# Entry norms of block 2: three squares summed by TensorE, five added on POOL; the first gated pair of the convolution feed-forward multiplied on VectorE

**Profiler page.** The page is one execution under the profiler, slowest core; times in us unless marked ns, Lnnn a source line. Parts: engine busy times, 40 slices in busy tenths (PEclk is TensorE's granted clock), DMA queues, the critical chain, the costliest instruction groups (busy, mean ns, idle before and its releaser), DMA issues.

```text
span 2112.7 us, 39969 instructions
## 1 busy us (share of the span) xinstructions
PE 2088.3 (99%) x17510; PEld 2011.1 (95%) x17510; DVE 1475.6 (70%) x1746; ACT 1108.4 (52%) x1360; POOL 128.7 (6%) x114
## 2 busy tenths in 40 slices
PE   8999999999999999999999999999999999999998
PEld 8999999999999999999999899999999989999998
DVE  5556856655655576765558998667777999766776
ACT  5444365534544446454444566656555385755555
POOL 0001000100100000010000000001000000001000
PEclk9999999999999999999999999999999999999999
DMA  7555544555465554366655544445654554454552
GB/s 269 183 189 175 174 143 160 188 191 199 161 214 197 190 172 146 112 217 209 218 180 167 171 145 150 143 160 200 210 193 145 165 176 144 140 172 158 195 185 100
DMA packets 286863, 369.90 MB, mean 175 GB/s; under 512 B 10290, under 2 KB 259298, under 8 KB 286562
## 3 DMA queue, kind: packets, MB, share of 16 engines
q1 hardware_dynamic: 281426, 361.54, 51.5%
q10 hardware_dynamic: 5264, 5.82, 0.9%
HBM read 365.50 MB, written 1.05 MB: 173 GB/s over the span
## 4 chain that ended last, share of the span: by engine, by line
PE 83%; DVE 12%; ACT 3%; issue 1%; DMA 0%; POOL 0%; SPq 0%; DVEq 0%; ACTq 0%
PE ps L637 24%; PE ps L639 24%; PE ps L638 24%; DVE wlo L1919 4%; DVE sq L2561 3%; ACT whi L1347 1%; PE ps L768 1%; PE ps L770 1%; PE ps L772 1%; PE ps L686 1%; PE ps L724 1%; PE ps L726 1%; PE ps L725 1%; PE ps L919 0%; PE ps L1124 0%
## 5 line engine op out<-in xcount | busy, mean ns | idle before, releaser
L637 PE MATMUL ps<-hhi,whi 128*128 128x256 f32 x3792 | 1071.5, 283 | 11.7 <-DVE hlo L1925 4.8
L1919 DVE TENSOR_TENSOR wlo<-raw,whi 128x2048 fp32r<-128x2048 f32 (+1 forms) x345 | 779.3, 2259 | 391.0 <-ACT whi L1347 391.0
L639 PE MATMUL ps<-hhi,wlo 128*128 128x256 f32 x3792 | 1052.3, 277 | 0.0
L638 PE MATMUL ps<-hlo,whi 128*128 128x256 f32 x3792 | 1052.2, 277 | 0.0
L1347 ACT ACTIVATE whi<-raw 128x2048 fp32r<-128x2048 f32 (+1 forms) x347 | 653.0, 1886 | 638.2 <-PE ps L639 547.2
L637 PEld LDWEIGHTS ps<-hhi,whi 128*128 128x128 f32 x3792 | 712.9, 188 | 26.6 <-issue 8.9
L638 PEld LDWEIGHTS ps<-hlo,whi 128*128 128x128 f32 x3792 | 712.2, 188 | 4.1 <-issue 3.3
L639 PEld LDWEIGHTS ps<-hhi,wlo 128*128 128x128 f32 x3792 | 713.7, 188 | 0.3
L637 PE MATMUL ps<-hidhi,whi 128*128 128x256 f32 x880 | 243.4, 277 | 0.6 <-DVE hidlo L2345 0.6
L639 PE MATMUL ps<-hidhi,wlo 128*128 128x256 f32 x880 | 243.2, 276 | 0.0
L638 PE MATMUL ps<-hidlo,whi 128*128 128x256 f32 x880 | 243.1, 276 | 0.0
(11 more groups left out here) (308 smaller groups left out, 2163.1 us busy)
## 6 DMA issues: line engine op xcount, KB each, us to landing
raw<-in_ffn_w_up SPq DMA_DIRECT2D x88, 1024.0 KB, 5.1
raw<-in_w_in SPq DMA_DIRECT2D x68, 1024.0 KB, 5.1
raw<-in_ffn_w_down SPq DMA_DIRECT2D x66, 1024.0 KB, 4.8
raw<-in_ffn_w_gate SPq DMA_DIRECT2D x43, 1024.0 KB, 5.2
raw<-in_w_gate SPq DMA_DIRECT2D x32, 1024.0 KB, 5.4
raw<-in_w_branch SPq DMA_DIRECT2D x16, 1024.0 KB, 4.9
raw<-in_nsa_cmp_w SPq DMA_DIRECT2D x8, 1024.0 KB, 5.4
raw<-in_w_out SPq DMA_DIRECT2D x6, 1024.0 KB, 4.9
```

Of the source, the lines that this page charges most:

```text
L637: pe.matmul(o, w_hi, m_hi, start=start, stop=False, skip_group_check=True)
L638: pe.matmul(o, w_hi, m_lo, start=False, stop=False, skip_group_check=True)
L639: return pe.matmul(o, w_lo, m_hi, start=False, stop=stop, skip_group_check=True)
L1919: dve.tensor_tensor(wlo[:, slot, 0:n], raw[:, slot, 0:n], whi[:, slot, 0:n].bitcast(F32), ALU.subtract) \
```

**Old kernel.**

- time, median of 3: 2119.44 us (2117.42 to 2119.73)
- profiled execution: time, span: 2114.63 us, 2112.7 us
- TensorE matmul busy, share of the span: 2088.3 us, 99%
- VectorE, ScalarE, POOL busy: 1475.6, 1108.4, 128.7 us
- granted TensorE clock, mean: 0.998
- chain that ended last, by engine: PE 83%, DVE 12%, ACT 3%
- POOL's add of one square (128x256), as in block 1: 738 ns
- VectorE's 128x512 product or subtraction in SBUF, its weight subtraction: 0.69 us, 2.29 us
- from one 128x256 matmul's start to the next, near 50 us and near 1430 us: 0.113 us
- the same near 125 us and near 1440 us: 0.118 us

**Computes.**

```python
def rms_norm_2(x, g):
    xf = x.astype(jnp.float32)
    y = xf * lax.rsqrt(jnp.mean(xf * xf, axis=-1, keepdims=True) + NORM_EPS)
    return (y * g.astype(jnp.float32)).astype(x.dtype)

def second_block(x, ...):
    for l in range(DEPTH):
        h = rms_norm_2(x, norm_mix_pre[l])
        ...
        x = x + rms_norm_2(mix, norm_mix_post[l])
        hf = rms_norm_2(x, norm_ffn_pre[l])
        u = causal_depthwise_conv(hf @ ffn_w_up[l], ffn_conv_w[l], ffn_conv_b[l])
        gate, val = jnp.split(u, 2, axis=-1)
        f = (jax.nn.gelu(gate, approximate=True) * val) @ ffn_w_down[l]
        x = x + rms_norm_2(f, norm_ffn_post[l])
    return x
```

**Modification.** In the three pre norms TensorE sums the squares of chunks 0, 1 and 2 as before. POOL adds those of chunks 3 to 7 into ssum (four adds), and TensorE sums ssum once, as the last of the group. ScalarE's waits for free buffers and the counts of the semaphores follow. In the convolution feed-forward VectorE multiplies the first gated pair, which POOL did, and VectorE's split of the unit in slot 0 moves from behind the reciprocal to behind the two takes from PSUM. The first feed-forward of block 1 gets the six unread transposes at pair 2 as well as at pair 7.

```diff
@@ -101,8 +101,11 @@
 BLK_STEPS = 8
 SC_STEPS, SC_DEN = 4, 7
 COL_NORMS = ("final", "post", "pre", "post", "pre", "post", "pre", "post")
-COL_SQUARES = {"final": KC, "post": KC // 2, "pre": KC}
-COL_SUMS = {"final": KC, "post": 1, "pre": KC}
+PRE_ALONE = 3
+PRE_ADDS = KC - PRE_ALONE - 1
+COL_SQUARES = {"final": KC, "post": KC // 2, "pre": PRE_ALONE}
+COL_SUMS = {"final": KC, "post": 1, "pre": PRE_ALONE + 1}
+PLAIN_NORMS = 3 * DEPTH - 1
 POST_STEPS = KC + 2
 
 
@@ -119,6 +122,11 @@
 def pre_event(m):
 
     return 2 + 2 * m
+
+
+def pre_adds_before(m):
+
+    return PLAIN_NORMS * (KC - 1) + m * PRE_ADDS
 
 
 def steps_before(e):
@@ -701,7 +709,15 @@
 
             def pre_sums(e, k):
 
-                column_sums(e, k, sq, k % 4, k == 0, k == KC - 1).then_inc(col_sum, 1)
+                column_sums(e, k, sq, k, k == 0, False).then_inc(col_sum, 1)
+
+            def pre_rest(m):
+
+                pe.wait_ge(ssum_step, pre_adds_before(m + 1))
+                for t in range(TT):
+                    last = pe.matmul(bank(2, t, 1), ssum[:, t * P:(t + 1) * P], ones[:, 0:1], start=False, stop=True,
+                                     skip_group_check=True)
+                last.then_inc(col_sum, 1)
 
             def final_sums(k):
 
@@ -793,7 +809,7 @@
                         pe.wait_ge(first_kept, 1)
                     if f == 0 and p == PAR_PAIR + 2:
                         pe.wait_ge(par_ready, len(PAR_TILES))
-                    if p == {0: PAR_PAIR + 2, 2: 3}.get(f, 2):
+                    if p in {0: (2, PAR_PAIR + 2), 2: (3,)}.get(f, (2,)):
                         unit_ready(2, uses(0) + p - 1)
                         turns_between(5 - odd)
                     column_block(2, uses(0) + p - 1, gate_bank(p, odd))
@@ -867,10 +883,10 @@
                 e = pre_event(m)
 
                 def sums(k):
-                    if k:
+                    if 1 <= k <= PRE_ALONE:
                         pre_sums(e, k - 1)
 
-                enter(units, KC * hn, ENTER_LAG, sums, lambda: pre_sums(e, KC - 1))
+                enter(units, KC * hn, ENTER_LAG, sums, lambda: pre_rest(m))
                 widened(e, steps_before(e) + 1, (rstd[:, SEQ:SEQ + TT],))
 
             def final_start(units, hn):
@@ -1386,11 +1402,21 @@
 
             def pre_norm(m, x_event, gain, split, split_next=None):
 
-                column_norm(pre_event(m), x_event, par[:, gain:gain + KC], split)
-                column_roots(pre_event(m), bank(2, 0, TT))
+                e = pre_event(m)
+                for c in range(KC):
+                    act.wait_ge(x_updated, KC * x_event + c + 1)
+                    h_high(par_col(gain + c), c)
+                    if 4 <= c < 4 + PRE_ALONE:
+                        act.wait_ge(col_sum, col_before(COL_SUMS, e) + c - 3)
+                    elif c >= 4:
+                        act.wait_ge(ssum_step, pre_adds_before(m) + 1)
+                    act.activation(sq[:, c % 4, :], xT[:, c, :], ACT.Square).then_inc(col_sq if c < PRE_ALONE else sq_ready, 1)
+                    if c == KC // 2:
+                        split()
+                column_roots(e, bank(2, 0, TT))
                 if split_next is not None:
                     split_next()
-                keep_wide(pre_event(m))
+                keep_wide(e)
 
             def final_norm(split):
 
@@ -1864,6 +1890,16 @@
                     pool.tensor_tensor(ssum, sq[:, 0, :] if c == 1 else ssum, sq[:, c % 4, :], ALU.add) \
                         .then_inc(ssum_step, 1)
 
+            def sum_rest(m):
+
+                for n in range(PRE_ADDS):
+                    pool.wait_ge(sq_ready, PLAIN_NORMS * KC + m * (PRE_ADDS + 1) + n + 2)
+                    if n:
+                        pool.wait_ge(ssum_step, pre_adds_before(m) + n)
+                    c = PRE_ALONE + 1 + n
+                    pool.tensor_tensor(ssum, sq[:, PRE_ALONE % 4, :] if n == 0 else ssum, sq[:, c % 4, :], ALU.add) \
+                        .then_inc(ssum_step, 1)
+
             def ffn(f, n):
                 fp = f * PAIRS
                 if n:
@@ -1891,9 +1927,10 @@
 
             def ffn_conv(l):
                 fp = (2 * DEPTH + l) * PAIRS
+                sum_rest(2 * l)
                 pool.wait_ge(h_ready, KC * (3 * DEPTH + 2 + 2 * l))
                 zero(pad2[:, :, :, 0:2].rearrange("p w c t -> p (w c) t"), pad_zero)
-                for p in range(0, PAIRS - 1):
+                for p in range(1, PAIRS - 1):
                     pool.wait_ge(act_done, fp + p + 1)
                     pool.wait_ge(conv_up, (l * PAIRS + p + 1) * 4)
                     pool.wait_ge(hid_ready, fp + p)
@@ -1901,6 +1938,8 @@
                         .then_inc(scaled_done, 1)
 
             def mixer2(l):
+                if l:
+                    sum_rest(2 * l - 1)
                 pool.wait_ge(h_ready, KC * (3 * DEPTH + 1 + 2 * l))
 
                 zero(ghid.rearrange("p v m g n -> p (v m g) n")[:, :, NCMP:], pads)
@@ -2066,11 +2105,9 @@
                 dve.scalar_tensor_tensor(xT[:, c, :], xT[:, c, :], par_col(C_FINAL + c), bank(3, SEQ, SEQ), ALU.mult, ALU.mult) \
                     .then_inc(x_updated, 1)
 
-            def pre_rstd(m, split_next=None):
+            def pre_rstd(m):
 
                 column_rstd(pre_event(m), rstd[:, SEQ:SEQ + TT])
-                if split_next is not None:
-                    split_next()
                 dve.wait_ge(col_kept, pre_event(m) + 1)
 
             dve.wait_ge(setup_done, N_SETUP)
@@ -2315,7 +2352,7 @@
                 fp = (2 * DEPTH + l) * PAIRS
                 cp = l * PAIRS
                 split_lo(2, uses(0))
-                pre_rstd(2 * l, lambda: split_lo(0, uses(0) + 1))
+                pre_rstd(2 * l)
                 dve.wait_ge(pad_zero, l + 1)
 
                 def take(p, w, slot, u):
@@ -2345,10 +2382,18 @@
                     dve.tensor_tensor(hidlo[:, buf, :, :], hidf.rearrange("p (c t) -> p c t", c=2),
                                       hidhi[:, buf, :, :].bitcast(F32), ALU.subtract).then_inc(hid_ready, 1)
 
+                def hidden(p):
+                    dve.wait_ge(act_done, fp + p + 1)
+                    dve.wait_ge(conv_up, (cp + p + 1) * 4)
+                    dve.tensor_tensor(hidf, act_out, conv2[:, 1, :, :].rearrange("p c t -> p (c t)"), ALU.mult) \
+                        .then_inc(scaled_done, 1)
+
                 take(0, 0, 0, uses(0))
                 take(0, 1, 1, uses(0))
+                split_lo(0, uses(0) + 1)
                 taps(0, 0)
                 taps(0, 1)
+                hidden(0)
                 split_lo(1, uses(0) + 1)
                 hidden_lo(0, 0)
 
@@ -2372,10 +2417,7 @@
                 taps(p, 0)
                 take(p, 1, 0, uses(0) + p)
                 taps(p, 1)
-                dve.wait_ge(act_done, fp + p + 1)
-                dve.wait_ge(conv_up, (cp + p + 1) * 4)
-                dve.tensor_tensor(hidf, act_out, conv2[:, 1, :, :].rearrange("p c t -> p (c t)"), ALU.mult) \
-                    .then_inc(scaled_done, 1)
+                hidden(p)
                 hidden_lo(p, p % 2)
                 if l + 1 < DEPTH:
                     split_lo(0, uses(0) + PAIRS)
```

**After the run.** New time over old: 0.9973, so close to no change.

The changed kernel takes 2111.48 us (median of 20 executions, 2105.96 to 2119.96), the kernel before 2118.8 us (20 executions, 2111.59 to 2127.18). The ratio is 0.9973, 95% interval 0.9961 to 0.9985: 5.7 us faster, between 3.2 and 8.3; the two medians as such lie 7.3 us apart, which is inside that interval. A second series, 12 executions against 17, gave 0.9975 (0.9959 to 0.999).

A forecast was written before the change was run, and what follows sets the result against it. TensorE, busy 99% of the span, was taken to bound the kernel. Norms -5.4, transposes +0.6 and gated pairs +0.2 gave -4.6 us, from 2119.4 to 2114.8 us, range 2111.5 to 2118.5.

The forecast's parts named there:

- a column sum costs 0.45 us, four of them 1.8 us per norm: Entry norms: each column sum on TensorE costs about 0.45 us; removing four saves 1.8 us per norm, 5.4 us in three.
- POOL's adds hold nothing up: Entry norms: ssum is whole near 1418.3, TensorE asks for it near 1420.3, so no wait, estimated.
- VectorE's line of work keeps the wait before the first down product at 0.6 us: First gated pair: hidlo near 1434.7, TensorE's arrival at 1434.1; wait and slower spacing stay, 0.1 us against, twice.
- six transposes more cost 0.6 us and win nothing: First feed-forward: added transposes lose 0.6 us; matmuls around 50 us already run at 0.113, so nothing is won back.
- The sum: Whole kernel: -5.4 + 0.6 + 0.2 = -4.6 us, from 2119.4 to 2114.8 us.
- The strongest way to the other side, a long stretch at the slower spacing: Some 2,000 more matmuls at the slower spacing, 0.0045 us each, cost 9 us, ending near 2124 us; slower given 0.09.

**Why the prediction was right, and which of its terms were mis-sized.**

The change made the kernel faster by 5.7 us (interval 3.2 to 8.3), where 4.6 us were forecast. The main cause is the one foreseen: in each of three pre norms TensorE, busy for 99% of the span, issues four column sums fewer. An entry is here the stretch from its first matmul behind a post norm to the matmuls that widen the pre norm. With the norm part alone put into the kernel before, the three entries went from 15.26, 15.40 and 15.22 us to 13.72, 13.73 and 13.72, together 4.7 us less, and the kernel ran at 0.9969 of the time before (0.995 to 0.9989).

- **Step: a column sum costs 0.45 us, four of them 1.8 us per norm.** The price was right, the total was not reached. With two sums removed instead of four an entry was 0.93 us shorter, 0.46 per sum; with four it was 1.53 us shorter. The prediction gave 5.4 us for three norms, and 4.7 were measured; the difference is the next step.
- **Step: POOL's adds hold nothing up.** This step missed. It asked only whether ssum is whole when TensorE wants it, and that held: nothing waited there. The adds cost on VectorE. An hlo (the low part of h, which VectorE makes) that starts while POOL adds took 0.96 us instead of 0.48, and TensorE, now without sums to fill the time, waited 0.15 us for one and lost 0.1 us more at the matmul behind it. With the adds taken out, five squares left out of the mean square and otherwise the same matmuls, the entry went from 13.73 to 13.47 us, which is 1.79 us below before, the 1.8 us of the prediction. So the adds take back 0.25 us per norm, 0.8 us in all. The Trainium skill, SBUF — State Buffer, section "Who interferes with whom", says that a DVE instruction with two SBUF inputs contends with a GpSimd instruction that reads SBUF; the trace agrees, with 0.96 against 0.48 us.
- **Step: VectorE's line of work keeps the wait before the first down product at 0.6 us.** This missed too, by 0.45 us per layer. With VectorE's multiply alone put into the kernel before, the step from the last up matmul to the first down matmul went from 0.59 us at the faster spacing to 0.15 us, of which 0.113 is the normal spacing. The line was right in its order, multiply, weight subtraction, hidlo (the low part of the product), but both ends of the wait were mis-sized. hidlo was put at 1434.7 and the widening matmuls at 1424.80 less 1.8, so 11.7 us apart; the trace of the changed kernel has 11.3 (1432.34 to 1443.66). TensorE's arrival was put at 1434.1, but the rows that the prediction reads give 1436.61 - 0.51 - 1.8 = 1434.3, and the trace has it 11.3 us behind the widening, as it was before the change. So hidlo is ready just when TensorE comes for it. The prediction does not say how 1434.7 was added up, so which of its terms was too long stays open. A sum of durations would err this way: in the trace VectorE's next instruction starts about 0.08 us before the one ahead ends (1440.17 + 0.69 is 1440.86, and the next starts at 1440.78), and the fourteen from the takes to hidlo, 11.1 us end to end, took 10.3. POOL's own multiply took 2.88 us where its median is 1.30, and it stood beside VectorE's weight subtraction of 2.29 us; in the trace before, the four such multiplies that ran beside one took 2.88 to 3.23 us, and the 16 that did not took 1.30.
- **Step: six transposes more cost 0.6 us and win nothing.** They cost 0.67 us each time. In one of four traces with them a stretch at 0.118 us ended with them; in the other three the spacing was fast before them. In all four traces without them it was fast there anyway. In times it does not show: without them the kernel took 0.9987 of the time before (0.9966 to 1.0008), which cannot be told from the 0.9973 with them.
- **The sum.** 4.7 for the norms, 0.9 for the pair in two layers, less 0.7 for the transposes: 4.9 us, inside the measured interval. The two misses had opposite signs, -0.7 and +1.1 us, so that 4.6 came so near is in part luck. The 0.9 holds where TensorE comes at the faster spacing in both layers; in the trace before, the wait in layer 1 was 0.26 us only.
- **The strongest way to the other side, a long stretch at the slower spacing.** Such stretches exist, and each of their matmuls costs the 0.0045 us that was said, but they stand in traces of every form of the kernel, the one before too. The longest, through a whole feed-forward of block 1, costs 6.7 us and stood in six of eight traces, with and without the parts of the change. The kernel before lost 14.1 us to spacing above 0.1133 us in its profile, the changed one 20.1, and their spans therefore look alike. That is where the 5 us of the stages went in the profiled pair of executions. Whether the change moves the chance of such a stretch was not measured; over 20 executions each it did not outweigh the gain.

**What to carry to other kernels.**

Where TensorE is the bound, count the small matmuls in its stream by the distance between starts: here a sum with one output column still took 0.46 us, as much as four large ones. Before such work is moved to POOL, look at which VectorE instructions it will run beside, not only at when its result is due. And where executions scatter by more than the effect, compare the same stage from start to start in several traces: the entries with four sums fewer lay between 13.72 and 13.76 us in 11 of 12 cases, while the times moved by 14 us.

**What the runs showed of the hardware.**

**Two spacings.** Back-to-back 128x256 matmuls start either 113.3 or 117.8 ns apart, with the granted clock at 1.00 in both, and keep one of the two for up to 190 us. Timeline of the changed kernel around 605 us, where a slow stretch goes on through the six transposes:

```profile
604.83 0.28 PE L646 MATMUL ps<-hidlo,whi 128*128 128x256 f32 x1
604.95 0.28 PE L647 MATMUL ps<-hidhi,wlo 128*128 128x256 f32 x1
605.07 0.82 PE L660 MATMUL ps<-ident,xT 128*128 128x128 f32 x6
605.64 0.37 PE L645 MATMUL ps<-hhi,whi 128*128 128x256 f32 x1
...
606.20 0.28 PE L646 MATMUL ps<-hlo,whi 128*128 128x256 f32 x1
606.32 0.28 PE L647 MATMUL ps<-hhi,wlo 128*128 128x256 f32 x1
606.44 0.28 PE L645 MATMUL ps<-hhi,whi 128*128 128x256 f32 x1
606.56 0.28 PE L646 MATMUL ps<-hlo,whi 128*128 128x256 f32 x1
```

A feed-forward of block 1 that is slow from its start loses 6.7 us against one that is fast. In eight traces of seven forms of the kernel the loss to spacing was 14.1 to 24.2 us (2.1 us more if every pair is counted), and the spans 2112.0 to 2121.8. That it is what scatters the times of one form by 14 to 16 us is likely but not shown: the two traces of the changed kernel differ by 1.8 us in it, and the one that lost less had the longer span. Behind the wait that ended at 1436.61 in the kernel before, the spacing was the slower one, and behind the six transposes at 1442.38 it was the faster. Left aside the last feed-forward, whose down matmuls are 128x512, the six transposes were met 21 times in the slow spacing and followed by the fast one 14 times; met 23 times in the fast one, they never ended it. What decides between the two is open, and was not tried.

**POOL beside VectorE.** An add of 128x256 on POOL took 0.74 us alone and made an hlo or xT of VectorE that began in its first 0.12 us 0.96 us long, for 0.48 or 0.42, in all nine cases of the changed kernel. Where VectorE began first, its instruction kept its 0.41 to 0.49 us, and an add that began 0.12 us into an hlo took 0.95. That so short an add reaches TensorE by way of VectorE was not expected.
